# Starting the rwkv triangle inversion from 16x16 blocks that GpSimd inverts, by way of DRAM, with three head pairs in flight

### What does this kernel compute?

```python
def step(state, inp):
    r_t, w_t, k_t, v_t, kk_t, b_t = inp
    sa = jnp.einsum('bhvk,bhk->bhv', state, -kk_t)
    state = (state * w_t[:, :, None, :] + sa[..., None] * b_t[:, :, None, :]
             + v_t[..., None] * k_t[:, :, None, :])
    y = jnp.einsum('bhvk,bhk->bhv', state, r_t)
    return state, y
...
_, y = lax.scan(step, state0, (tm(rh), tm(wh), tm(kh), tm(vh), tm(kk), tm(bh)))
```

### What was edited?

The masked triangles of a pair are stored to DRAM; eight small DMAs read their 64 diagonal 16x16 blocks back, one block to a partition. GpSimd inverts them by rows in 14 steps of a product and an addition. Sixteen small DMAs store the inverses and their transposes into two zeroed DRAM matrices, and two DMAs load those as the start of levels 4, 5 and 6 on TensorE. The order of the work is changed: a pair's head and its first gram come two rounds before its states, so that three pairs are in flight; x, which nobody needs in this stage, is stored to DRAM and its memory used for the added buffers, and loaded again at the end. The grams of the two heads of a pair alternate on TensorE by chunk.

```diff
-LEVELS = 7
+LEVELS, SEED = 7, 4
+BASE = 1 << SEED
...
 def rwkv_sync(k, mlp_stage):
...
+    for n, name in enumerate(("inverses", "inverses_t")):
+        k.sp.dma_start(k.io[name], k.io["zeros"]).then_inc(*k.s.zeroed.tick(*(["all"] if n else [])))
+    k.sp.wait_ge(*k.s.x.at((mlp_stage, KT - 1)))
+    k.sp.dma_start(k.io["x_kept"], k.X[:, :, :]).then_inc(*k.s.x_kept.tick("x"))
...
-    k.AT = [sb(f"rw_at{i}", [P, T]) for i in range(2)]
-    k.BT = sb("rw_bt", [P, T])
+    x = k.X[:, :, :]
+    k.AT = [sb(f"rw_at{i}", [P, T])[:, :] for i in range(2)] + [x[:, 0, :]]
+    k.BT = [sb("rw_bt", [P, T])[:, :], x[:, 1, :]]
+    k.KD = [x[:, 2, :], x[:, 3, :]]
     k.BK = [sb(f"rw_bk{i}", [P, 2, NB, P]) for i in range(2)]
     k.GM = [[sb(f"rw_g{i}{u}", [P, 3, NB, P]) for u in range(2)] for i in range(2)]
-    k.LT = [[sb(f"rw_lt{i}{u}", [P, NB, P]) for u in range(2)] for i in range(2)]
-    k.IX = [sb(f"rw_x{u}", [P, T]) for u in range(2)]
-    k.XT = [[sb(f"rw_xt{i}{u}", [P, NB, P]) for u in range(2)] for i in range(2)]
+    k.LT = [sb(f"rw_lt{i}", [P, 2, T])[:, :, :] for i in range(2)]
+    k.IX = [sb("rw_x", [P, 2, T])[:, :, :], x[:, 4:6, :]]
+    k.XT = [sb(f"rw_xt{i}", [P, 2, T])[:, :, :] for i in range(2)] + [x[:, 6:8, :]]
+    k.LB, k.XB = k.ssq_[0:HD, 0:BASE * BASE], k.ssq_[0:HD, BASE * BASE:2 * BASE * BASE]
+    k.ZB, k.OB = k.ssq2_[0:HD, 0:BASE * BASE], k.ssq2_[0:HD, BASE * BASE:2 * BASE * BASE]
...
-def core_order(prepare, invert, states, gates):
-
-
-    preparing = prepare(0)
-    for _ in preparing:
-        pass
-    for j in range(KT + 1):
-        if j == KT:
-            preparing = gates()
-        following = prepare(j + 1) if j + 1 < KT else iter(())
-        side_by_side(chain(preparing, invert(j) if j < KT else ()), chain(states(j - 1) if j else (), until_head(following)))
-        preparing = following
+    b, a, kd, r = k.BT[j % 2], k.AT[j % 3], k.KD[j % 2], k.R[:, j, :]
+    return (b, a, "s_lt_t"), (b, r, "s_le_t"), (kd, a, "s_lt_t"), (kd, r, "s_le_t")
+
+
+def weave(*parts):
+
+    for _, n in sorted(((i + 0.5) / steps, n) for n, (_, steps) in enumerate(parts) for i in range(steps)):
+        next(parts[n][0], None)
+    for part, _ in parts:
+        for _ in part:
+            pass
+
+
+HEAD, FIRST, INVERT, STATES, REST, GATES = 15, 2, 4 * (LEVELS - SEED) + 2, 3 * NB + 2, 7, 2 * (KT - 1)
+
+
+def core_order(head, first, invert, states, rest, gates):
+
+
+    for j in range(-2, KT + 1):
+        parts = []
+        if j >= 0:
+            parts.append((invert(j), INVERT) if j < KT else (gates(), GATES))
+        if j >= 1:
+            parts.append((states(j - 1), STATES))
+        if j < KT:
+            resting = 0 if j == -1 else j if j > 0 else None
+            parts.append((chain(rest(resting) if resting is not None else (),
+                                chain(head(j + 2), first(j + 2)) if j + 2 < KT else ()),
+                          REST * (resting is not None) + (HEAD + FIRST) * (j + 2 < KT)))
+        weave(*(p for p in parts if p[1]))
 
 
...
+    def first(j):
+        pe.wait_ge(*s.prep.at(("bt", j)))
+        gram(j, 0)
+        yield
+        yield
+
+    def rest(j):
+        pe.wait_ge(*s.prep.at(("rt", j)))
+        for x, src in enumerate((k.BT[j % 2], k.KD[j % 2])):
             out = take(k, ("bk", j, x), s.bk, (j, x))
-            pe.wait_ge(*s.prep.at(event))
             for t in range(NB):
                 mm = pe.transpose(out[:, t * P:t * P + P], src[:, t * P:t * P + P], c("ident"))
             mm.then_inc(*s.bk_turned.tick((j, x)))
         yield
-        for u in range(2):
-            hs = slice(HD * u, HD * u + HD)
-            for n, (left, right, _) in enumerate(grams(k, j)):
-                out = take(k, ("gram", j, u, n), s.masked, (j, u, n))
-                pe.wait_ge(*s.prep.at(("rt", j)))
-                for t in range(NB):
-                    ts = slice(t * P, t * P + P)
-                    mm = pe.matmul(out[:, ts], left[hs, ts], right[hs, ts], start=True, stop=True)
-                mm.then_inc(*s.gram.tick((j, u, n)))
-                yield
+        for n in range(1, 4):
+            gram(j, n)
+            yield
+            yield
 
     def invert(j):
-        i = j % 2
-        for u in range(2):
-            out = take(k, ("lt", j, u), s.x_seed, (j, u))
-            pe.wait_ge(*s.masked.at((j, u, 0)))
-            for t in range(NB):
-                mm = pe.transpose(out[:, t * P:t * P + P], k.LT[i][u][:, t, :], c("ident"))
-            mm.then_inc(*s.lt_turned.tick((j, u)))
-            yield
-        for lv in range(1, LEVELS + 1):
+
+        LT, IX, XT = k.LT[j % 2], k.IX[j % 2], k.XT[j % 3]
+        for lv in range(SEED, LEVELS + 1):
             for u in range(2):
-                if lv > 1:
+                if lv > SEED:
                     pe.wait_ge(*s.inv.at((j, lv - 1, u)))
                 else:
-                    pe.wait_ge(*s.x_seed.at((j, u)))
+                    pe.wait_ge(*s.x_start.at(j))
                 if lv < LEVELS:
                     out = take(k, ("lx", j, lv, u), s.mx, (j, lv, u))
                     for t in range(NB):
-                        mm = pe.matmul(out[:, t * HD:t * HD + HD], k.LT[i][u][:, t, :], even(k.IX[u][:, t * P:t * P + P], lv),
-                                       start=True, stop=True)
+                        ts = slice(t * P, t * P + P)
+                        mm = pe.matmul(out[:, t * HD:t * HD + HD], LT[:, u, ts], even(IX[:, u, ts], lv), start=True, stop=True)
                     mm.then_inc(*s.lx.tick((j, lv, u)))
-                if lv > 1:
+                if lv > SEED:
                     out = take(k, ("xt", j, lv, u), s.xt, (j, lv, u))
                     for t in range(NB):
-                        mm = pe.transpose(out[:, t * P:t * P + P], k.IX[u][:, t * P:t * P + P], c("ident"))
+                        mm = pe.transpose(out[:, t * P:t * P + P], IX[:, u, t * P:t * P + P], c("ident"))
                     mm.then_inc(*s.x_turned.tick((j, lv, u)))
                 yield
             if lv == LEVELS:
...
 def core_vector(k):
...
-        i = j % 2
-        for u in range(2):
-            dve.wait_ge(*s.masked.at((j, u, 0)))
-            dve.wait_ge(*s.ident_put.at((j, u)))
-            dve.copy_predicated(k.XT[i][u][:, :, :], mask(k, "level0T"), k.LT[i][u][:, :, :]).then_inc(*s.x_seed.tick((j, "t", u)))
-        for u in range(2):
-            dve.wait_ge(*s.lt_turned.at((j, u)))
-            dve.copy_predicated(by_chunk(k.IX[u][:, :]), mask(k, "level0"), by_chunk(k.bank["lt", j, u][:, :])).then_inc(
-                *s.x_seed.tick((j, u)))
-            yield
-        for lv in range(1, LEVELS + 1):
+        for lv in range(SEED, LEVELS + 1):
             for u in range(2):
                 if lv < LEVELS:
                     dve.wait_ge(*s.lx.at((j, lv, u)))
...
 def core_gpsimd(k):
     pool, s = k.pool, k.s
-    ident4 = k.c("ident").unsqueeze(1).to_broadcast([P, NB, P])
     pool.wait_ge(*s.linear.at(("rwkv_k", KT - 1)))
+    pool.wait_ge(*s.x_kept.at("x"))
+    for i in range(2):
+        pool.memset(k.LT[i], 0.0).then_inc(*s.cleared.tick())
     for i in range(2):
         for u in range(2):
-            pool.memset(k.GM[i][u][:, :, :, :], 0.0).then_inc(*s.cleared.tick())
-            pool.memset(k.LT[i][u][:, :, :], 0.0).then_inc(*s.cleared.tick(*(["all"] if (i, u) == (1, 1) else [])))
+            pool.memset(k.GM[i][u][:, :, :, :], 0.0).then_inc(*s.cleared.tick(*(["all"] if (i, u) == (1, 1) else [])))
     for j in range(KT):
-        i = j % 2
-        for u in range(2):
-            if j:
-                pool.wait_ge(*s.x_turned.at((j - 1, LEVELS, 1)))
-            pool.tensor_copy(by_chunk(k.IX[u][:, :]), ident4).then_inc(*s.ident_put.tick())
-            if j >= 2:
-                pool.wait_ge(*s.state_mm.at(("end", j - 2)))
-            pool.tensor_copy(k.XT[i][u][:, :, :], ident4).then_inc(*s.ident_put.tick((j, u)))
+        invert_blocks(k, j)
+
+
+def invert_blocks(k, j):
+
+
+    pool, s = k.pool, k.s
+    square = lambda ap: ap.rearrange("p (s t) -> p s t", t=BASE)
+    L, Z, X, O = (square(ap) for ap in (k.LB, k.ZB, k.XB, k.OB))
+    pool.wait_ge(*s.l_blocks.at(j))
+    if j:
+        pool.wait_ge(*s.x_blocks.at(j - 1))
+    pool.tensor_copy(Z, L).then_inc(*s.base_step.tick())
+    pool.wait_ge(*s.base_step.now())
+    pool.memset(k.ZB[:, 0:BASE * BASE:BASE + 1], 1.0).then_inc(*s.base_step.tick())
+    for r in range(1, BASE - 1):
+        rows, right = slice(0, r), slice(r + 1, BASE)
+        shape = [HD, r, BASE - 1 - r]
+        pool.wait_ge(*s.base_step.now())
+        pool.tensor_tensor(O[:, rows, right], Z[:, rows, r:r + 1].to_broadcast(shape), L[:, r:r + 1, right].to_broadcast(shape),
+                           ALU.mult).then_inc(*s.base_step.tick())
+        pool.wait_ge(*s.base_step.now())
+        pool.tensor_tensor(Z[:, rows, right], Z[:, rows, right], O[:, rows, right], ALU.add).then_inc(*s.base_step.tick())
+    pool.wait_ge(*s.base_step.now())
```

(163 more changed lines are left out.)

24 lines of the change are left out of this document (7 added, 17 removed).

### What did one profiled run look like?

How to read it: one execution, slowest core, us unless ns; L and a number is a source line. 1 busy time by engine, 2 the same in 40 slices (tenths; PEclk the granted TensorE clock), 3 DMA queues, 4 the chain that set the end, 5 groups by cost and what they waited for, 6 DMA issues and landing times.

```text
span 2914.5 us, 32063 instructions
## 1 busy us (share of the span) xinstructions
PE 2729.1 (94%) x13070; PEld 2128.6 (73%) x13070; DVE 1099.4 (38%) x1802; ACT 863.7 (30%) x1209; POOL 991.1 (34%) x386
## 2 busy tenths in 40 slices
PE   8989999998989999998999998999969988799997
PEld 6757788875658888884788886888857724588885
DVE  3763411227524555544320314312253534521124
ACT  3353422322321222223331423222232232322221
POOL 5675344342230000001343442344344311344341
PEclk9999999999987999998999999999979987799998
DMA  4211223332110000001223322323222200132320
GB/s 137 58 30 48 98 89 100 101 109 67 58 49 1 1 1 1 1 1 46 91 96 101 100 89 73 102 93 96 87 64 87 87 0 29 58 94 95 101 92 39
DMA packets 124666, 194.41 MB, mean 67 GB/s; under 512 B 9077, under 2 KB 55626, under 8 KB 124394
## 3 DMA queue, kind: packets, MB, share of 16 engines
q1 hardware_dynamic: 123264, 189.12, 20.3%
q10 hardware_dynamic: 1258, 3.24, 0.3%
HBM read 190.25 MB, written 2.10 MB: 66 GB/s over the span
## 4 chain that ended last, share of the span: by engine, by line
PE 84%; DVE 9%; issue 3%; ACT 2%; POOL 1%; DMA 0%; DVEq 0%; SPq 0%; ACTq 0%; POOLq 0%
PE bank L515 21%; PE bank L517 20%; PE bank L516 20%; PE bank L1918 3%; PE bank L1937 3%; PE bank L1896 3%; PE bank L1924 1%; DVE h_lo L612 1%; PE bank L2517 1%; PE bank L2518 1%; DVE score L909 1%; POOL prob L1031 1%; DVE top L906 1%; DVE ssq L644 1%; PE bank L1961 1%
## 5 line engine op out<-in xcount | busy, mean ns | idle before, releaser
L498 POOL TENSOR_TENSOR w_lo<-raw,w_hi 128x2048 fp32r<-128x2048 f32 (+2 forms) x174 | 789.9, 4540 | 1304.0 <-ACT w_hi L467 1304.0
L515 PE MATMUL bank<-h_hi,w_lo 128*128 128x512 f32 x1832 | 737.2, 402 | 42.3 <-DVE h_lo L612 32.7
L517 PE MATMUL bank<-h_hi,w_hi 128*128 128x512 f32 x1832 | 723.1, 395 | 0.0
L516 PE MATMUL bank<-h_lo,w_hi 128*128 128x512 f32 x1832 | 722.8, 395 | 0.0
L467 ACT ACTIVATE w_hi<-raw 128x2048 fp32r<-128x2048 f32 (+2 forms) x174 | 327.2, 1881 | 799.2 <-PE bank L517 799.2
L515 PEld LDWEIGHTS bank<-h_hi,w_lo 128*128 128x128 f32 x1832 | 349.9, 191 | 152.3 <-DVE h_lo L612 38.2
L516 PEld LDWEIGHTS bank<-h_lo,w_hi 128*128 128x128 f32 x1832 | 350.6, 191 | 74.6 <-issue 3.9
L517 PEld LDWEIGHTS bank<-h_hi,w_hi 128*128 128x128 f32 x1832 | 349.7, 191 | 74.6
L515 PE MATMUL bank<-u_hi,w_lo 128*128 128x512 f32 x512 | 199.2, 389 | 0.0
L516 PE MATMUL bank<-u_lo,w_hi 128*128 128x512 f32 x512 | 199.2, 389 | 0.0
L517 PE MATMUL bank<-u_hi,w_hi 128*128 128x512 f32 x512 | 199.2, 389 | 0.0
(11 more groups left out here) (351 smaller groups left out, 3465.0 us busy)
## 6 DMA issues: line engine op xcount, KB each, us to landing
raw<-in_w_ffn_in SPq DMA_DIRECT2D x88, 512.0 KB, 4.7
raw<-in_mlp_w_up SPq DMA_DIRECT2D x32, 1024.0 KB, 5.5
raw<-in_mlp_w_down SPq DMA_DIRECT2D x32, 1024.0 KB, 5.0
raw<-in_w_ffn_out SPq DMA_DIRECT2D x20, 1024.0 KB, 5.1
raw<-in_rwkv_w_rkv SPq DMA_DIRECT2D x12, 1024.0 KB, 5.1
raw<-in_w_mix_in SPq DMA_DIRECT2D x12, 1024.0 KB, 5.1
raw<-in_dsa_w_in SPq DMA_DIRECT2D x8, 1024.0 KB, 5.3
raw<-in_dsa_w_o SPq DMA_DIRECT2D x8, 512.0 KB, 6.1
```

Source lines behind the costliest of these rows:

```text
L498: pool.tensor_tensor(k.Wl[w][:, 0:n], raw[:, 0:n], k.Wh[w][:, 0:n], ALU.subtract).then_inc(*s.w_lo.tick(i))
L515: pe.matmul(out, wl, xh, start=first, stop=False)
L516: pe.matmul(out, wh, xl, start=False, stop=False)
L517: return pe.matmul(out, wh, xh, start=False, stop=last)
```

### How long did it take before?

| what | value |
|---|---|
| time, median of 3 | 2916.77 us |
| the profiled execution | 2915.78 us, span 2914.5 us |
| PE busy over the span | 2729.1 us (94%) |
| PE / DVE / ACT / POOL busy in 1100 to 1150 us | 49.32 / 29.03 / 12.71 / 0.00 us of 50 |
| the same in 1000 to 1050 us | 49.33 / 28.17 / 14.41 / 2.29 us of 50 |
| PE busy, granted clock in 880 to 900 us | 20.00 of 20 us, 0.50 of full |
| granted clock, 950 to 1300 us | 1.00 of full |
| PE busy, granted clock in 800 to 880 us | 68.50 of 80 us, 0.83 of full |
| DMA in 1000 to 1300 us | 1 GB/s |

### Did it help?

Run time went down by 4.4%.

The changed kernel takes 2785.82 us (median of 4 runs, 2782.3 to 2796.17) against 2916.53 us before (4 runs): ratio 0.9556, 95% interval 0.9529 to 0.9583, 131 us less. 2835 us was forecast, with a range of 2795 to 2890.

The account below looks back on a forecast made before the run. The prediction took TensorE to bound the recurrence stage: 2917 - 115 (removed work) + 25 (first pair) + 8 (tighter waits) = 2835 us, range 2795 to 2890, with a 0.91 chance of being faster.

Parts of the forecast that it names:

- Whatever leaves TensorE's program is gained: Recurrence stage: TensorE, busy 49.3 of every 50 us, sets the time; work removed there is gained if nothing new ends later.
- The removed work: TensorE, per pair: level 1 to 3 products 10.5, inverse transposes 2.7, triangle transposes 1.2; 14.4 us, 115 over eight pairs.
- About 36 us of a pair's estimated 50 would be left: Steady rounds: the stage's 440 us make an estimated 50 us a pair, of which about 36 stay after the removal.
- The alternating grams may give a little back: Gram products on TensorE: a possible small gain, given no size and no term in the sum.
- Tighter waits in the steady rounds may cost 8 us: Steady rounds of the recurrence stage: tighter waits may add 8 us, entered in the sum as +8.
- The first pair: Start of the stage: the short round before leaves perhaps 20 to 25 us of the path open; +25 in the sum.
- is just hidden: DRAM and GpSimd chain beside TensorE: 30 to 34 us, GpSimd about 10 of it, against one round of about 36 us.
- the forecast's way to the slow side: GpSimd operations and small DRAM pieces cost double, the chain of about 55 us paces every pair, near 2970 us; slower 0.06.

### Why was the prediction right in its direction and wrong in its size?

**The main cause.** The kernel got 131 us faster because TensorE, which set the time of this stage, has 14.4 us less of the inversion to do for each of eight pairs, and because the new order lets that turn into time. With the order of the changed kernel and no DRAM path, all levels on TensorE took 2897.9 us and the low levels left out 2762.6 us: 135 us. The whole way from before is 2916.5 - 23.5 (grams of the two heads alternated, in the old order) + 4.8 (new order) - 135.3 (levels 0 to 3) + 23.3 (the path by DRAM and GpSimd) = 2785.8 us, each step between two measured kernels.

**"Whatever leaves TensorE's program is gained": right here, but not for the reason given.** The forecast read it from TensorE's 99% busy share alone. Taken out of the old order, the same levels gave only 71 us: TensorE was then busy 88% of 1000 to 1150 us, waited for the next pair's operations on VectorE and ScalarE, and ran partly at half the clock. The forecast took three pairs in flight for a means to hide the DRAM path. They are also what gives TensorE other work while a head is prepared: without the path, the two orders differ by 59 us (2821.8 against 2762.6), and with all levels in place by next to nothing (2893.1 against 2897.9).

**The removed work: right.** 14.4 us a pair were forecast. The period of a steady round fell from 54.80 to 35.34 us, by 19.5, of which the levels are 14.4 by the prices of their groups. The steady rounds of the kernels between say nearly the same: 52.25 us with the grams alternated in the old order, 48.8 us in the new order with all levels, 35.27 us with the low levels left out there, 35.34 us with the path put in. So the levels' removal took 13.5 us a round, and grams and order together 6.0. The 135 us between medians is more than 8 x 14.4 = 115 us; the kernel with all levels in the new order also had two 20 us stretches at half the clock inside its rounds, some 20 us by my estimate, and a longer slow start, that the other had not.

**About 36 us of a pair's estimated 50 would be left: right by luck.** A round before was 54.80 us, not 50, and it fell by 19.5 us, not 14.4. The two errors cancel, and 35.3 us were left.

**"The alternating grams may give a little back": the step that failed, a term mis-sized.** The change makes the grams of the two heads together and alternates them. This entered the sum as zero and is 4.3 us a round by the traces, 34 us in all: eight groups of four products at 1.08 us became four groups of eight at 1.09 us. Without the alternation the changed kernel took 2804.2 us, 18 us more. The rest comes of putting both heads' grams together, which made eight products 1.64 us instead of 2.16; that half is read from the traces and was not run alone. Both halves put into the kernel before gave 23 us of the 34, where the steps of the states then waited for ScalarE's copies and the clock dipped now and then.

**"Tighter waits in the steady rounds may cost 8 us": not there.** The round came out 0.8 us shorter than levels and grams explain, and TensorE was busy 98.2 us of 1000 to 1100, where it had been busy 98.7.

**The first pair: somewhat too dear.** 25 us were put down for it. The first inversion began 59.9 us into the stage, against 42.5 before, 17.4 us later, and 45.0 with the path taken out. The end of the stage, for which nothing was put down, took 3.9 us more; the two ends cost 21 us.

**The path "is just hidden": right, with one part wrong.** Forecast were 30 to 34 us (the parts as written add up to 29 to 33) against a round of 36; it was 32.8 us against 35.3. Store, block reads, stores and loads were sized well (2.9, 4.9, 7.0 and 5.7 us for the first pair); GpSimd took 15.0 us for the first pair and 12.2 to 12.6 in steady rounds, not 10. The margin was tested: with each of GpSimd's 14 products computed twice the kernel took 2822.6 us, 37 us more. The path (37.8 us) then outlasts the round, TensorE waits 4.2 us for the loads in 200 us, and its clock is at half for 35 us in two stretches, whose cause is open. So the forecast's way to the slow side, a path longer than a round, was some 3 us a pair away.

By the two traces the stage became 132.5 us shorter, where the sum had 115 - 25 - 8 = 82, so some 50 us were missed: 34 are the grams, 12 are costs that came out at 21 us and not 33 (no stalls, and the ends), and 4 are left in the rounds, which no part explains.

### What carries over to other kernels?

A full TensorE says that removing its work can pay, not that the order of the program can turn it into time: look at what the removed instructions were covering, and at how much independent work stands beside each wait once they are gone. When products use only half of the array's rows, put those of the two halves next to each other and alternate them; here the loop order alone gave 18 us of the 131. A serial path beside the main engine that is hidden by 3 us in 35 is a thin margin, and doubling one of its parts finds it: some 5 us more of it cost 37 us.

### What did the runs show of the hardware that was not expected?

- TensorE's clock fell to half for 20 us (978 to 998 us, and again at 1182 us) in a kernel where it had been busy 37.33 of the 38 us and 32.00 of the 32 us before, the last 18 us before the first fall without a gap. The Trainium skill, "TensorE: Matmul & The Clock Gate", "What's actually happening", has the slow state follow idleness and the full clock follow sustained work; these rows don't agree, and the measurement decides. What made it fall is open.
- GpSimd's small dependent operations hardly follow their size: 373 ns on average for 64x14 and 384 ns for 64x54 in the additions; over additions of all sizes the median is 286 ns and the longest 1329 ns. A 256-column copy with a transposed read took 731 ns, a plain one 448 ns.
- Each small DMA holds SyncE's queue 0.33 us, and sixteen follow each other every 0.37 us: 5.8 us of the path's 32.8 are only issue.
- Four 64-row products took 1.08 us between other work and, with eight in a row, 0.82 us per four, before any alternation.
